# GpSimd computes the own chunk's forget gates and keys, and takes its share of the low halves four units later

### What is the reference?

```python
proj = xn @ w_in
q, fp, iv, og, lx, ly, ga, gb = split(proj)
f = lbh + (1.0 - lbh) * sigmoid(fp)       # forget gate
logf, kk = log(f), 1.0 - f                # kk is the key
o, S_new = hgrn2(silu(q), kk, iv, logf, S0)
```

### Which lines change?

`own_keys` moves from VectorE's slot to GpSimd, which runs it after the tails of all eight LRU blocks and ahead of its first low half; the wait for the masks falls away, as GpSimd wrote them itself. The order of the six operations is slightly different. GpSimd takes its 320 columns of a low half from unit U_Q + 6 on, no longer from U_Q + 2; in the four units between, VectorE makes all 1024 columns of the first piece.

```diff
 def pool_cols(u):
-    return POOL_COLS if U_Q + 2 <= u < U_FFN else 0
+    return POOL_COLS if U_Q + 6 <= u < U_FFN else 0
...
         @block.gpsimd
         def _(eng):
-            cp = eng.tensor_copy
+            cp, tt = eng.tensor_copy, eng.tensor_tensor
+            ch = Chain(eng, E("pool_order"))
+
+            def own_keys():
+
+                eng.wait_ge(E("f_own"), 1)
+                A, c = lbp[:, 0:NH], lbp[:, NH:2 * NH]
+                ch.link(tt(heads(FO), heads(FO), per_head(c, OWN), MUL))
+                ch.then_wait(tt(FS, FS, per_head(c, NS), MUL))
+                ch.link(tt(kss[:], per_head(c, NS), FS, SUB))
+                ch.link(tt(heads(KO), per_head(c, OWN), heads(FO), SUB))
+                tt(FS, FS, per_head(A, NS), ADD)
+                tt(heads(FO), heads(FO), per_head(A, OWN), ADD).then_inc(E("own_ready"), 1)
...
             for n in range(KT):
                 carried(n)
+            own_keys()
             for u in range(U_Q + 2, U_FFN):
                 low(u)
...
-            def own_keys():
-
-                eng.wait_ge(E("f_own"), 1)
-                eng.wait_ge(E("masks_ready"), LEVELS)
-                A, c = lbp[:, 0:NH], lbp[:, NH:2 * NH]
-                ch.link(tt(heads(FO), heads(FO), per_head(c, OWN), MUL))
-                ch.then_wait(tt(FS, FS, per_head(c, NS), MUL))
-                ch.link(tt(heads(KO), per_head(c, OWN), heads(FO), SUB))
-                ch.link(tt(kss[:], per_head(c, NS), FS, SUB))
-                tt(heads(FO), heads(FO), per_head(A, OWN), ADD)
-                tt(FS, FS, per_head(A, NS), ADD).then_inc(E("own_ready"), 1)
...
-                if i == SLOTS + 1:
-                    own_keys()
```

### What does the profiler show before the change?

The page is one execution under the profiler, slowest core; times in us unless marked ns, Lnnn a source line. Parts: engine busy times, 40 slices in busy tenths (PEclk is TensorE's granted clock), DMA queues, the critical chain, the costliest instruction groups (busy, mean ns, idle before and its releaser), DMA issues. The chain is left out here.

```text
span 406.2 us, 5103 instructions; the slowest of 8 cores (399.4 to 406.2 us)
## 1 busy us (share of the span) xinstructions
PE 376.2 (93%) x1816; PEld 265.6 (65%) x1816; DVE 336.8 (83%) x527; ACT 259.8 (64%) x358; POOL 84.5 (21%) x101
## 2 busy tenths in 40 slices
PE   2989999999999999989999999899569999999994
PEld 2868878888888888755566677555335555556562
DVE  3798416699799799699999969997868999999992
ACT  4774441574563763388786767863678787787881
POOL 0009000101001002135737513691500000000010
PEclk9999999999999999999999999999897999999998
DMA  7994522202222020599887562999998999999970
GB/s 202 317 312 136 200 105 104 103 23 95 92 104 79 26 103 2 178 319 315 263 271 234 182 223 98 307 324 270 362 335 284 316 344 347 343 336 350 358 298 31
DMA packets 14371, 88.25 MB, mean 217 GB/s; under 512 B 1906, under 2 KB 2290, under 8 KB 4168
## 3 DMA queue, kind: packets, MB, share of 16 engines
q1 hardware_dynamic: 13834, 85.50, 62.5%
q0 software_dynamic: 512, 2.43, 1.8%
HBM read 86.03 MB, written 1.89 MB: 216 GB/s over the span
## 5 line engine op out<-in xcount | busy, mean ns | idle before, releaser
L294 DVE TENSOR_TENSOR wl<-raw,wh 128x1024 fp32r<-128x1024 f32 (+2 forms) x100 | 112.9, 1167 | 24.6 <-ACT wh L464 24.3
L464 ACT ACTIVATE wh<-raw 128x1024 fp32r<-128x1024 f32 (+1 forms) x100 | 98.6, 1033 | 47.7 <-PE bank L1326 22.7
L1386 PE MATMUL bank<-wh,turned 128*66 128x512 f32 x272 | 88.5, 407 | 3.3 <-issue 1.1
L1386 PEld LDWEIGHTS bank<-wh,turned 128*66 128x66 f32 x272 | 37.9, 142 | 29.7 <-issue 4.8
L1386 PE MATMUL bank<-wl,turned 128*66 128x512 f32 x136 | 54.8, 403 | 0.0
L1326 PE MATMUL bank<-xgh,wh 128*128 128x512 f32 x128 | 52.2, 408 | 0.0
L1326 PE MATMUL bank<-xgh,wl 128*128 128x512 f32 x128 | 49.9, 390 | 0.0
L1326 PE MATMUL bank<-xgl,wh 128*128 128x512 f32 x128 | 49.9, 390 | 0.0
L294 DVE TENSOR_TENSOR wl<-xt,wh 128x1024 fp32r<-128x1024 f32 (+1 forms) x36 | 42.2, 1205 | 8.2 <-ACT wh L464 8.0
L294 POOL TENSOR_TENSOR wl<-raw,wh 128x320 fp32r<-128x320 f32 x17 | 36.3, 2134 | 52.7 <-ACT wh L464 52.7
L464 ACT ACTIVATE wh<-xt 128x1024 fp32r<-128x1024 f32 x36 | 36.1, 1050 | 14.5 <-PE bank L1386 8.9
(11 more groups left out here) (246 smaller groups left out, 664.0 us busy)
## 6 DMA issues: line engine op xcount, KB each, us to landing
raw<-in_wts SPq DMA_DIRECT2D x48, 1024.0 KB, 8.3
xt<-in_wts SPq DMA_DIRECT2D x18, 1024.0 KB, 10.0
late<-in_wts SPq DMA_DIRECT2D x10, 1024.0 KB, 10.3
xt<-in_xt SPq DMA_DIRECT2D x8, 256.0 KB, 8.1
raw<-in_w SPq DMA_DIRECT2D x4, 256.0 KB, 6.0
gw<-in_gw SPq DMA_DIRECT2D x1, 1024.0 KB, 16.7
gw<-in_shg SPq DMA_DIRECT2D x1, 1024.0 KB, 7.4
out_hg_s<-gw POOLq DMA_DIRECT2D x1, 1024.0 KB, 4.4
```

What stands on the lines that cost most here:

```text
L294: return eng.tensor_tensor(wl[:, u % PARTS, c0:c1], raw_unit(u)[:, c0:c1], wh[:, u % PARTS, c0:c1].bitcast(F32), SUB)
L464: act(wh[:, u % PARTS, c0:c1], raw_unit(u)[:, c0:c1], AF.Copy).then_inc(E("hi_ready"), 1)
L1386: o = mm(bank[0:M], x[:, k], w[:, kk * width:(kk + 1) * width], start=start and kk == 0 and n == 0, stop=stop and kk == 3 and n == 2)
```

### How fast was the old version?

| what | before |
|---|---|
| time, median of 3 runs | 409.0 us (407.7 to 429.0) |
| the profiled execution's own time | 408.2 us |
| its span, slowest core (1) | 406.2 us, cores 399.4 to 406.2 |
| PE busy | 376.2 us (93%) |
| DVE busy | 336.8 us (83%) |
| ACT busy | 259.8 us (64%) |
| POOL busy | 84.5 us (21%) |
| POOL copies of 128x3 (line 424) | 8, mean 586 ns |
| POOL low halves of 128x320 (line 294) | 30 in all |
| granted TensorE clock, core 1 | 0.983 |

### Did it help?

The edit cost 1.4% of the run time.

The changed kernel takes 413.2 us (412.4 to 414.4, 4 runs) where the kernel before takes 408.4 us in the median of 4. One of those four, at 429.0 us, fell in the chip's slower state and is left out of the ratio, which is 1.0138 with a 95% interval of 1.0104 to 1.0172, so 5.6 us slower (0.0138 x 408 us). The forecast was 408.8 us.

A forecast was written before the change was run, and what follows sets the result against it. Only TensorE's idle time was taken to come back, at most about 2 us; half a microsecond lost at unit 16 and some 0.7 us won later gave about -0.2 us: 408.8 us, 8 in 10 between 406.8 and 411.5 us.

The forecast's parts named there:

- GpSimd needs 4.2 to 7.5 us for three large operations and 0.9 to 1.5 us for three small ones; the keys are ready between 181.7 and 185.5 us.: Gates and keys on GpSimd, ready 181.7 to 185.5 us: unit 16 starts 0.9 us earlier to 1.9 us later.
- Slower by over 2%, about 420 us, if GpSimd is starved; VectorE soon runs out of free buffers, which ends the starving, so this is unlikely.: Case at the transposes: three operations starved by gapless VectorE, TensorE stands up to 16 us, about 420 us; chance 0.04.
- The low half of unit 16 is no longer last, so 0.9 us come back.: TensorE before unit 16: its 0.90 us idle for that half goes; unit 16 could start near 183.7 us, 0.9 us earlier.
- VectorE is relieved by 1.4 us net, and some 0.7 us come back later.: VectorE loses 2.9 us of gates and keys, gains 1.5 us of low halves; TensorE idles less later, some 0.7 us.

### Why was the prediction wrong?

The forecast was 408.8 us, no change; the kernel became 1.38% slower (interval 1.04 to 1.72%), 413.2 us.

The main cause: the six operations that compute the gates and keys were moved to GpSimd, and the fifth of them was held up until VectorE stopped. It works on 16 columns, took 6.19 us and ended 0.07 us after VectorE's last back-to-back operation. TensorE, which needs the completion signal of the sixth, stood 7.38 us at the eight transposes of the samples' keys, ahead of its next weight unit, unit 16. With one added wait that stops VectorE for 1.11 us at that place, the same operation took 0.66 us and the kernel 0.9989 (0.9968 to 1.0009) of the time before. With the gates and keys back on VectorE and the rest of the change kept it was 0.9975 (0.9944 to 1.0006).

- **GpSimd needs 4.2 to 7.5 us for three large operations and 0.9 to 1.5 us for three small ones; the keys are ready between 181.7 and 185.5 us.** This step failed. The three large ones took 2.00 + 2.02 + 1.03 = 5.05 us, inside the range. The three small ones took 1.19 + 1.08 + 6.19 = 8.5 us. The keys were signalled at 189.1 us though GpSimd started a microsecond earlier than reckoned. The step priced an operation by its columns, from a minimum and a median of other operations, when what set its duration was the work of another engine. That holds for the four that were not held up for long, too: beside VectorE they took 2.00, 1.19, 1.08 and 2.02 us, while 512 columns took 1.03 us once VectorE stood and 16 columns at most 0.66 us. The trace of the kernel before showed that kind: one 320-column operation of GpSimd had taken 7.39 us.
- **Slower by over 2%, about 420 us, if GpSimd is starved; VectorE soon runs out of free buffers, which ends the starving, so this is unlikely.** The mechanism was named and is what happened; its likelihood and its size were judged wrong. It reckoned with three starved operations and up to 16 us of stall (which would give 425 us, not 420); there was one, and a stall of 7.38 us. The starving does end when VectorE runs out of buffers, at 188.0 us, but by then it had lasted 6 us, and one starved operation is enough. When the transposes waited for a signal of the keys alone, TensorE got past them and freed buffers, and the starving grew to 10.67 us.
- **The low half of unit 16 is no longer last, so 0.9 us come back.** The 0.9 us wait for that half is gone, but behind a stall of 7.38 us. The sum had no term for the clock, as it had no stall: after the stall TensorE worked at the lower of its two levels for a while, 1.9 us in all (eight transposes 1.87 instead of 1.03 us, five products 2.27 instead of 1.23 us). From the tanh to the transposes the changed kernel needs 189.14 - 174.92 = 14.22 us, before it was 182.69 - 175.92 = 6.77 us: 7.45 us more. To the sixth product of unit 16 it is 192.93 - 174.92 = 18.01 us against 185.85 - 175.92 = 9.93 us: 8.1 us more. In the median of the cores 7.3 us of lateness are left at the end of the profiled execution; the time, which goes by the slowest core, is 5.6 us longer.
- **VectorE is relieved by 1.4 us net, and some 0.7 us come back later.** VectorE's busy time fell from 336.8 to 334.2 us, but no time clear of noise came of it. With the stall mostly removed by the added wait and the keys still on GpSimd, the kernel was as fast as before and no faster. GpSimd's work also slowed VectorE: two pieces of 1024 columns took 3.20 us beside it and 2.35 us with the gates and keys back on VectorE and GpSimd idle, and TensorE waited 1.57 us for them instead of 0.72 us.

The Trainium skill states in "SBUF — State Buffer", section "Who interferes with whom", that a VectorE instruction with two SBUF inputs contends with a GpSimd instruction that reads SBUF. In its section "SBUF: two separate sides" the same page of the Trainium skill says that whichever of two such instructions starts first has the shared pair of ports for its whole length, while the other blocks. The traces agree with the blocking: GpSimd's held-up operations ended 0.07 to 0.08 us after VectorE stopped, in three kernels with stops at 188.01, 191.53 and 182.21 us, and VectorE was held up in its turn (2.06 instead of 1.21 us for a piece). They also show something that a lock for one instruction at a time does not account for. The 16-column operation started at 181.89 us, the VectorE instruction then running ended at 182.47 us, and GpSimd still stayed out while VectorE ran six more. Which of VectorE's operations, or what else, lets GpSimd in was not tried and stays open.

The traces at hand narrow it a little. In the kernel before, the 7.39 us operation ended at 196.25 us, while VectorE ran operations with only one SBUF tensor (the sample states, from 195.45 us), and not during the low halves ahead of them. With the gates and keys on VectorE and only the low halves' share moved, a 320-column operation took 7.72 us and ended at 193.67 us, again among those operations, which had begun at 192.87 us. But in the kernel with the added wait a low half of GpSimd got in among VectorE's low halves after 4.47 us (core 0), with no gap and no such operation there.

### What carries over to other kernels?

Before a piece of work goes to GpSimd, look at what VectorE does in the same microseconds, not at how long GpSimd takes elsewhere: if VectorE has no gap there, GpSimd's operation can take twice as long, and in the worst case, whatever its size, it lasts until VectorE stops. Give GpSimd only work whose result is needed later than VectorE's next gap, and keep it out of the front of its queue if others stand behind it. Where an operation must be done there and then, one short wait on VectorE can be cheaper than the stall that it prevents: 1.11 us of it took back the whole 1.4% that this kernel had lost.

### What did the runs show of the hardware that was not expected?

- GpSimd is not sure of a turn between VectorE's instructions. Its 16-column operation stayed out across six of them in the changed kernel (6.19 us) and across eleven (10.67 us) when the transposes no longer waited for it, also across VectorE operations on two partitions with a single tensor input (184.67 us, 1.40 us for two, in the changed kernel). Yet four operations just before it each got their turn within about a microsecond, with VectorE as gapless as later.
- The slowing goes both ways. VectorE's pair of 1024-column pieces went from 2.35 to 3.20 us when GpSimd had begun an operation beside it; the second piece alone bore it, with 2.06 us.
- A stall of TensorE of 7.4 us, which had been busy at 2.4 GHz before it, was followed by work at 1.2 GHz (granted clock 0.50 from 189 to 193 us): 0.63 us instead of 0.39 us for a product, until 192.93 us, 3.8 us after TensorE had started again. After the stall of 1.84 us, with VectorE made to wait, the transposes ran at 1.03 us, as without one.
